# Down-projection weights cast once to bf16 in DRAM and read in reverse order, FFN post-norm sums on VectorE

## The edit

- The loops in the body issue 16 GpSimd DMAs that read each down tile in float32 from DRAM and write it in bf16 to a DRAM buffer `wds`, 8 during the up stage of S0 in layer 0, 8 during the attention of S1 for layer 1. All down tiles are then loaded from `wds` on SyncE's queue without a cast.
- The second half of a down stage goes through the output tiles from 7 down to 0; the last two tiles of the first half (KEEP) stay in SBUF, so that a unit makes 14 loads where it made 16.
- `STAT = "dve"`: in five of the six down stages (not the last) VectorE adds up the squares of the 8 output tiles in PSUM, and one float32 matmul with ones (two instructions) sums over the partitions.
- The modulation matmuls of a part share one PSUM bank, and one VectorE addition per part and condition stands where there were four.
- The gates of the last two chunks of an up stage go to VectorE. The scheduler's cost of a float32 matmul is halved.

```diff
...
 ROPE = "pe"
-STAT = "pe"
+STAT = "dve"
 STATN = "pe"
+KEEP = 2
+SCR = True
 SPLIT = False
...
     rrot = din("rrot", [128, 128]) if ROPE != "dma" else None
+    wds = nc.dram_tensor("wds", [2, 8, 128, NCF * 128], BF16, kind="Internal").ap() if SCR else None
     h_out = dout("h_out", [128, KC, TT])
...
             t = Tile(W, (ncols + 1023) // 1024)
-            P.dma("pool", lambda: w_t[:, t.slot * 1024:t.slot * 1024 + ncols], src, ncols * 512, writes=[t])
+            if isinstance(src, tuple):
+                P.dma("sp", lambda: w_t[:, t.slot * 1024:t.slot * 1024 + ncols], src[0], ncols * 256, reads=[src[1]], writes=[t])
+            else:
+                P.dma("pool", lambda: w_t[:, t.slot * 1024:t.slot * 1024 + ncols], src, ncols * 512, writes=[t])
             return t
+
+        def recast(l, after):
+            for m in range(8):
+                P.dma("pool", wds[l, m], wdn[l, m], NCF * 128 * 768, reads=after(m), writes=[("wds", l, m)])
 
...
             for part in parts:
+                pt_ = Tile(PB, 1)
                 for bi in range(4):
...
                         wf = lambda wt=wt: wv3(wt, 256)
-                    pt_ = Tile(PB, 1)
-
-                    def f(e, wf=wf, pt_=pt_):
+
+                    def f(e, wf=wf, pt_=pt_, bi=bi):
                         w3 = wf()
...
                             for kc in range(KC):
-                                ins = e.matmul(psv(pt_, 2 * j, 2), w3[:, kc, j * 128:(j + 1) * 128],
+                                ins = e.matmul(psv(pt_, 4 * bi + 2 * j, 2), w3[:, kc, j * 128:(j + 1) * 128],
                                                silu_t[:, kc * 2:kc * 2 + 2], start=(kc == 0), stop=(kc == KC - 1))
...
                     P.op("pe", f, reads=wk + ["silu"], writes=[pt_], cost=c_mm(16, 2))
-                    c0 = part * 8 + bi * 2
-                    modb = par[:, P_MODB + l * 48 + c0:P_MODB + l * 48 + c0 + 2]
-                    for v in range(2):
-                        P.op("dve", lambda e, v=v, c0=c0, pt_=pt_, modb=modb: e.tensor_tensor(
-                            out=mv[:, c0:c0 + 2, v], in0=psv(pt_, 0, 4).rearrange("p (c v) -> p c v", v=2)[:, :, v],
-                            in1=modb, op=ALU.add), reads=[pt_, "par"], writes=[("modT", l, part, bi, v)], cost=0.16)
-                    yield
-                mk = [("modT", l, part, bi, v) for bi in range(4) for v in range(2)]
+                    if bi < 3:
+                        yield
+                c0 = part * 8
+                modb = par[:, P_MODB + l * 48 + c0:P_MODB + l * 48 + c0 + 8]
+                for v in range(2):
+                    P.op("dve", lambda e, v=v, c0=c0, pt_=pt_, modb=modb: e.tensor_tensor(
+                        out=mv[:, c0:c0 + 8, v], in0=psv(pt_, 0, 16).rearrange("p (c v) -> p c v", v=2)[:, :, v],
+                        in1=modb, op=ALU.add), reads=[pt_, "par"], writes=[("modT", l, part, v)], cost=0.16)
+                yield
+                mk = [("modT", l, part, v) for v in range(2)]
                 spec = {1: (0, 0, True), 2: (1, 1, False), 4: (2, 2, True), 5: (3, 3, False)}.get(part)
...
         def modk(l, part, v):
-            return [("modT", l, part, bi, v) for bi in range(4)]
+            return [("modT", l, part, v)]
 
...
                 P.op(by, lambda e: e.tensor_tensor(out=fbv(rs), in0=psv(ss), in1=sqv(s), op=ALU.add), reads=[s, ss], writes=[rs], cost=cost)
-                P.op("pe", lambda e: e.matmul(psv(ss), ones32_t[:], fbv(rs), start=True, stop=True), reads=[rs, "ones32"], writes=[ss], cost=c_mm(1, 512, 4))
+                P.op("pe", lambda e: e.matmul(psv(ss), ones32_t[:], fbv(rs), start=True, stop=True), reads=[rs, "ones32"], writes=[ss], cost=c_mm(1, 512, 2))
 
...
 
-            def rstd_and_add(ct, ss, ys, rs):
+            def rstd_and_add(ct, ss, ys, rs, ms):
                 hc0 = U.h0 + ct * 512
...
                 rstd(ss, rs, fbv, 512, D)
-                for m in range(KC):
+                for m in ms:
                     yv, yk = ys[m]
...
                 ss = Tile(PB, 1)
-                ys = []
-                for m in range(KC):
-                    if nk == KC:
-                        if ci == 0:
-                            kept[m] = load_w(wsrc(m), nk * 128)
+                ys = {}
+                back = ci == 1 and nk > KC
+                for mi, m in enumerate(reversed(range(KC)) if back else range(KC)):
+                    if ci == 1 and m in kept:
                         wt = kept[m]
...
                         wt = load_w(wsrc(m), nk * 128)
+                        if nk == KC or m >= KC - KEEP:
+                            kept[m] = wt
                     b = Tile(PA, 1)
...
                         yk = G(c0 + hf * 512, c0 + hf * 512 + 512) + G(c0 + 1024 + hf * 512, c0 + 1024 + hf * 512 + 512)
-                    ys.append((yv, yk))
+                    ys[m] = (yv, yk)
                     P.op("act", lambda e, yv=yv, b=b: e.activation(out=yv(), in_=two(psv(b)), func=AF.Copy),
...
                          reads=[b], writes=[s], cost=c_act(512))
-                    if m == KC - 1:
+                    if mi == KC - 1:
                         rs = Tile(FB, 1)
-                    ones_sum(s, m, ss, rs if m == KC - 1 else None, STAT if nk > KC and not (last and U is PU) else "pe")
+                    ones_sum(s, mi, ss, rs if mi == KC - 1 else None, STAT if nk > KC and not (last and U is PU) else "pe")
                     yield
-                rstd_and_add(ct, ss, ys, rs)
+                rstd_and_add(ct, ss, ys, rs, list(ys))
                 if fix and ct == 0:
...
                              reads=[ev], writes=[ev], cost=c_act(1024), table="silu")
-                P.op(MUL, lambda e, c=c, g=evs[0], p_=evs[1]: e.tensor_tensor(out=a3[:, c, :], in0=evv(g, 0, 1024), in1=evv(p_, 0, 1024), op=ALU.mult),
+                P.op(MUL if c < NCF - 2 else "dve", lambda e, c=c, g=evs[0], p_=evs[1]: e.tensor_tensor(out=a3[:, c, :], in0=evv(g, 0, 1024), in1=evv(p_, 0, 1024), op=ALU.mult),
                      reads=evs, writes=G(c * 1024, (c + 1) * 1024), cost=c_dve(1024) if MUL == "dve" else c_pool(1024))
...
         def ffn_out_gen(U, l):
-            return proj_post_gen(U, l, 3, NCF, lambda m: wdn[l, m], rhs_a, AK, last=(l == 1),
+            return proj_post_gen(U, l, 3, NCF, (lambda m: (wds[l, m], ("wds", l, m))) if SCR else (lambda m: wdn[l, m]), rhs_a, AK, last=(l == 1),
                                  fix={"S0": None, "S1": True}.get(U.name, False), ypos=YP[("ffn%d" % l, U.name)])
...
                 zk = []
-                P.op("pe", lambda e: e.matmul(psv(b), rrot_t[:], evv(Y), start=True, stop=True), reads=[Y, "rrot"], writes=[b], cost=c_mm(1, 512, 4))
+                P.op("pe", lambda e: e.matmul(psv(b), rrot_t[:], evv(Y), start=True, stop=True), reads=[Y, "rrot"], writes=[b], cost=c_mm(1, 512, 2))
             P.op(COS, lambda e: e.tensor_tensor(out=evv(X), in0=evv(Y), in1=tab[:, 0, ct * 512:(ct + 1) * 512], op=ALU.mult),
...
                     P.op("pe", lambda e, db=db, a=acc["P"], st=st: e.matmul(psv(db), ones32_t[:], evv(a), start=st, stop=True),
-                         reads=[acc["P"], "ones32"], writes=[db], cost=c_mm(1, 512, 4))
+                         reads=[acc["P"], "ones32"], writes=[db], cost=c_mm(1, 512, 2))
                 rc = Tile(FB, 1)
...
                              (PU, lambda: norm_gen(S0, 1, 0, 0, by=STATN, split=SPLIT2), [3, 4, 5])):
-            run(weave(ffn_in_gen(U, 0), mod_gen(0 if U is S0 else 1, side), 0.75))
+            g_ = weave(ffn_in_gen(U, 0), mod_gen(0 if U is S0 else 1, side), 0.75)
+            if SCR and U is S0:
+                for i, _ in enumerate(g_):
+                    if i in (3, 5, 7, 9, 11, 13, 15, 17):
+                        m = (i - 3) // 2
+                        P.dma("pool", wds[0, m], wdn[0, m], NCF * 128 * 768, reads=[("ra", 2 * i)], writes=[("wds", 0, m)])
+            else:
+                run(g_)
             run(weave(ffn_out_gen(U, 0), nxt(), 1.3))
...
         run(attn_in_gen(S1, True, True))
-        run(attend_gen(S1))
+        for i, _ in enumerate(attend_gen(S1)):
+            if SCR and i % 11 == 10 and i < 88:
+                m = i // 11
+                P.dma("pool", wds[1, m], wdn[1, m], NCF * 128 * 768, reads=AK(m // 2, m % 2), writes=[("wds", 1, m)])
         run(weave(wo_gen(S1), norm_gen(S0, 1, 0, 0, split=SPLIT), 1.3))
...
```

## The computation

```python
def rms_norm(x, g):
    xf = x.astype(jnp.float32)
    y = xf * lax.rsqrt(jnp.mean(xf * xf, axis=-1, keepdims=True) + EPS)
    return (y * g.astype(jnp.float32)).astype(x.dtype)

def conv_ffn(u, w_up, conv_k, w_down):
    h = dwconv3(u @ w_up, conv_k)          # (B, L, 2*D_FF)
    g, up = jnp.split(h, 2, axis=-1)
    return (jax.nn.silu(g) * up) @ w_down

def gated_residual(h, y, g, gate):
    return h + gate * rms_norm(y, g)
...
        u_lat = modulate_norm(h_lat, norm_ffn_pre[i], s2l, sc2l)
        f_lat = conv_ffn(u_lat, ffn_w_up[i], ffn_conv[i], ffn_w_down[i])
        h_lat = gated_residual(h_lat, f_lat, norm_ffn_post[i], g2l)
```

## Where the time went without the edit

| what | value |
|---|---|
| time, three runs | 2645.8 us median (2643.9 to 2718.1) |
| profiled execution, time | 2642.8 us |
| its span, slowest core (core 4) | 2641.7 us |
| spans of the eight cores | 2621.4 to 2641.7 us |
| PE / DVE / ACT / POOL busy, share of the span | 93% / 65% / 52% / 32% |
| weight DMAs that cast (queue q0) | 205.02 MB written, 46.0% of 16 engines |
| DMAs without a cast (queue q1) | 30.72 MB, 3.6% of 16 engines |
| HBM read, written | 426.03 MB, 14.68 MB |
| down weight loads | 96 of 704.0 KB, 8.0 us from issue to landing |
| h_out stores on SyncE's queue | 48 of 256.0 KB, 10.7 us |

### Its profile

One profiled execution on the slowest core, in us unless ns is written; L12 is line 12 of the kernel. 1 busy time (PEld: TensorE's weight loads), 2 busy tenths in 40 slices (PEclk: granted clock), 3 DMA queues, 4 the chain that ended last, 5 costly groups with the idle time before them and its releaser, 6 DMA issues.

```text
span 2641.7 us, 35955 instructions; the slowest of 8 cores (2621.4 to 2641.7 us)
## 1 busy us (share of the span) xinstructions
PE 2468.5 (93%) x12007; PEld 1109.4 (42%) x12244; DVE 1728.7 (65%) x2084; ACT 1370.6 (52%) x1974; POOL 839.5 (32%) x783
## 2 busy tenths in 40 slices
PE   2999999998999999998999899998999899999997
PEld 1444444443444444444344334443444344444443
DVE  2658576774677476537899789974877467727733
ACT  3343435542345344436798679879744245424432
POOL 1010002341244034313677167720144124303420
PEclk9999999999999999999999999999999999999998
DMA  8756454547765866683020202033344754486457
GB/s 173 151 92 144 80 93 81 88 70 125 127 116 91 142 113 120 107 145 69 17 33 5 29 1 33 1 59 54 55 74 75 138 113 74 83 164 142 77 101 152
DMA packets 72165, 238.06 MB, mean 90 GB/s; under 512 B 7984, under 2 KB 9520, under 8 KB 71984
## 3 DMA queue, kind: packets, MB, share of 16 engines
q0 software_dynamic: 55280, 205.02, 46.0%
q1 hardware_dynamic: 16704, 30.72, 3.6%
HBM read 426.03 MB, written 14.68 MB: 167 GB/s over the span
## 4 chain that ended last, share of the span: by engine, by line
PE 75%; DVE 8%; DMA 7%; issue 6%; ACT 3%; POOL 0%; SPq 0%; DVEq 0%; ACTq 0%; POOLq 0%
PE ps L744 35%; PE ps L674 19%; PE ps L1007 5%; PE ps L1017 5%; DVE ev L836 4%; DMA wsl<-wdn 4%; PE ps L911 4%; PE ps L574 2%; DMA h<-x_in 2%; PE ps L1032 1%; PE ps L1064 1%; PE ps L941 1%; PE ps L957 1%; ACT ev L826 1%; DVE h L642 1%
## 5 line engine op out<-in xcount | busy, mean ns | idle before, releaser
L744 PE MATMUL ps<-u,wsl 128*128 128x512 bf16 x4508 | 1013.3, 380 | 29.5 <-DVE ev L836 21.2
L836 DVE SCALAR_TENSOR_TENSOR ev<-ps,par,ev 128x1023 f32<-128x1023 f32 (+1 forms) x528 | 665.3, 1278 | 211.8 <-ACT zb L830 120.0
L744 PEld LDWEIGHTS ps<-u,wsl 128*128 128x128 bf16 x4608 | 445.1, 98 | 571.9 <-issue 53.8
L674 PE MATMUL ps<-ra,wsl 128*128 128x512 bf16 x2814 | 657.9, 381 | 25.6 <-DMA wsl<-wdn 18.3
L841 POOL TENSOR_TENSOR ra<-ev 128x1024 bf16<-128x1024 f32 x132 | 315.3, 2389 | 415.9 <-DVE ev L836 294.3
L826 ACT ACTIVATE ev<-ps,par 128x1024 f32<-128x1024 f32 x264 | 293.7, 1113 | 296.0 <-PE ps L744 288.9
L674 PEld LDWEIGHTS ps<-ra,wsl 128*128 128x128 bf16 x2880 | 279.5, 98 | 366.6 <-issue 43.9
L1012 ACT ACTIVATE ev<-ps 128x1024 bf16<-128x1024 f32 x336 | 326.4, 1022 | 40.4 <-PE ps L1007 34.1
L1042 POOL TENSOR_TENSOR ev<-ev 128x512 f32<-128x512 f32 x192 | 223.8, 1166 | 56.1 <-ACT ev L1012 30.9
L839 ACT ACTIVATE ev<-ev 128x1024 f32<-128x1024 f32 x132 | 139.5, 1057 | 193.2 <-DVE ev L836 192.1
L636 DVE SCALAR_TENSOR_TENSOR ev<-ev,coef,fb 128x512 f32<-128x512 f32 x106 | 77.1, 764 | 242.4 <-ACT fb L562 242.2
(11 more groups left out here) (102 smaller groups left out, 2106.4 us busy)
## 6 DMA issues: line engine op xcount, KB each, us to landing
wsl<-wup POOLq DMA_DIRECT2D x132, 512.0 KB, 5.9
wsl<-wdn POOLq DMA_DIRECT2D x96, 704.0 KB, 8.0
wsl<-win POOLq DMA_DIRECT2D x24, 768.0 KB, 8.8
wsl<-modw POOLq DMA_DIRECT2D x29, 512.0 KB, 6.4
h<-x_in SPq DMA_DIRECT2D x48, 256.0 KB, 10.0
h_out<-h SPq DMA_DIRECT2D x48, 256.0 KB, 10.7
ra<-modw POOLq DMA_DIRECT2D x19, 512.0 KB, 12.6
wsl<-wqk POOLq DMA_DIRECT2D x30, 256.0 KB, 5.8
```

The lines of the kernel that those rows point to most:

```text
L674: ins = e.matmul(psv(b), w3[:, k, :], rhs_fn(k, ct), start=(k == 0), stop=(k == nk - 1))
L744: ins = e.matmul(psv(T, ct * 512, 512), w3[:, kc, lo:lo + 128], ud[:, kc, ct * 512:(ct + 1) * 512], start=(kc == 0), stop=(kc == KC - 1))
L836: return e.scalar_tensor_tensor(out=dst, in0=src, scalar=fck(j, s, c), in1=dst, op0=ALU.mult, op1=ALU.add)
```

## Measured

Faster: a run takes 0.81% less time than it did.

The kernel takes 2623.88 us after the change (median of 6 runs), 2645.85 us before (median of 6): 22.0 us less, a ratio of 0.9919 with a 95% interval of 0.9903 to 0.9935. The profiled execution's span is 2623.0 us on its slowest core, 2612.1 us on its fastest; before it was 2621.4 to 2641.7 us. Executions in which a die ran at a lowered clock are left out of this ratio, and of the times and ratios of the experiments.

What follows compares the result with a forecast made beforehand. The prediction took TensorE, busy 93% of the span, as the bound. Gains of about 37 us from down-weight waits, sums, squares and clock, less 10 us for float32 sums, gave 27 us: 2619 us, range 2592 to 2646.

Steps and rivals of the forecast that it cites:

- The waits for down weights: In the down stages, TensorE's 18.3 us in 15 waits for down weight DMAs would go, as each load reads half the bytes.
- The smaller engine time per byte: For the down loads, the queue without a cast was read from the table as spending less DMA engine time per byte.
- The sums: In the down stages, 80 bf16 ones matmuls (18.7 us) leave TensorE and ten float32 sums (10.6 us) come, netting 8 us.
- The waits for squares: In the down stages' sums, about half of TensorE's 11.6 us of waits for ScalarE's squares would go.
- The clock: In S0's two down stages, granted clock 0.96 would stay up without the gaps: 7 us, of which 5 counted.
- The charge of 10 us: In the down stages, each float32 sum waits for a chain ending in a VectorE PSUM addition: 1 us each, 10 us lost.
- The casts: The 16 casts run in an up stage and an attention stage, where the DMAs have room, and should cost nothing.
- The feared late first stage: First down stage waits for its copies; 8 casts late by 10 us each give about 2700 us; slower by over 2%: 0.06.

## Afterwards

### Why the prediction was right

The forecast was 2619 us (2592 to 2646), the time 2623.9: the direction and the range held. The main cause is the down weights' copy in bf16. With everything else of the change in place but the loads casting from float32 as before, the kernel took 2656.6 us, 33 us more than the changed kernel and more even than the kernel before; the six down stages took 521.8 us on the median core, with the copy 494.5.

- **The waits for down weights, forecast to vanish (18.3 us).** On the slowest core they went to 7.3 us, 11.0 less, and without the copy they were 30.2 us. The 18.3 us were the largest of the eight cores; the median core went from 12.6 to 7.3. A load landed in 4.4 us instead of 8.0, while TensorE spends 4.97 us on an output tile and its sum (one sum starts at 2608.26 us, the next at 2613.23 us in the kernel before). Loading the same copy through GpSimd's queue, as before, left 24.0 of the 27.3 us of the gain in the down stages: the absence of the cast and half the bytes read make the gain, not the queue. Which of these two counts more was not tried. The smaller engine time per byte, which the forecast read off the queue without a cast, is not the queue's doing either: the same 84 loads took 7.1% of the 16 engines' time on SyncE's queue and 7.5% on GpSimd's. With 16 loads in the old order the down stages took 496.4 us, so the two loads fewer and the reverse order were worth 1.9 us. The Trainium skill (DMA: Bandwidth & Descriptors, "Issuing engines are not separate DMA queues") says that DMAs started by ScalarE, SyncE or GpSimd run on the same 16 DMA engines, and that starting them on several engines saves only the time to issue them. The 3.3 us that the queue was worth here are small, as that would have it; whether they are issue time no run here shows.
- **The sums, forecast to net 8 us.** With the sums alone back on TensorE the down stages took 502.4 us in place of 494.5: 7.9 us. They seem to pay only where the loads don't hold TensorE: with casting loads and the sums on VectorE these stages took 521.8 us, hardly less than the 523.0 us of the kernel before. That run had the kept tiles and the reverse order too, so what the sums alone would do with casting loads is not shown. The two gains were added in the forecast as if each stood alone; no run shows the second without the first. And the up stages were 4.3 us shorter with the sums on TensorE (970.6 for 974.9), so part of the 7.9 us seems to be given back there; why was not followed up.
- **The waits for squares, forecast to halve from 11.6 us.** They fell to 5.0 us: right in size. The forecast named no cause, and the runs don't single one out: they fell to 6.1 us with the sums on TensorE and the copy in place, and to 5.2 us with the sums on VectorE and casting loads.
- **The clock, forecast to give 5 us.** On the slowest core the granted clock in both down stages of S0 went from 0.96 to 1.00, and back to 0.96 when the loads cast again. In one of them it stood at 0.50, which is 1.2 GHz, right behind a wait of 4.94 us for weights. A clock of 0.96 over 90.6 and 90.8 us is some 7 us, a little more than forecast.
- **The charge of 10 us for float32 sums that wait for VectorE was wrong.** TensorE's idle time before them was 0.0 us in 20 instructions: the order has other matmuls ahead of the sum while VectorE adds, as in this stretch of the changed kernel. Each takes 0.86 us, not the 1.06 us of the line view's busy time:

```profile
644.66 6.42 PE L687 MATMUL ps<-ra,wsl 128*128 128x512 bf16 x28
650.91 1.02 PE L596 MATMUL ps<-fb,ones 128*128 128x512 f32 x2
651.77 8.58 PE L687 MATMUL ps<-ra,wsl 128*128 128x512 bf16 x38
```

The sum starts at 650.91 us, the next matmul at 651.77 us. A bf16 sum in the kernel before takes 0.21 us in the same measure (2590.74 to 2590.95 us):

```profile
2590.74 0.38 PE L574 MATMUL ps<-sq,ones 128*128 128x512 bf16 x1
2590.95 2.54 PE L674 MATMUL ps<-ra,wsl 128*128 128x512 bf16 x11
```

- **What the forecast left out.** The changed modulation, whose four blocks of a part now share a PSUM bank, delays the start by 10.5 us on the median core: putting its blocks back in banks of their own ended the start at 183.4 us in place of 194.4. And halving the scheduler's estimate of a float32 matmul cost 4.8 us in the attention of S1, which came back in full (278.7 to 273.9 us) when the estimate alone was put back. The trace sides with the old estimate of four bf16 matmuls, as four times 0.21 us is 0.84 us. The Trainium skill (FP8 and Floating Point Precision, "TensorE Precision Notes") says that true float32 takes four passes through the array. The 0.86 us beside 0.21 us agree. The up stages grew by 2.9 us on the median core as well; the gates moved to VectorE lie there, and no run tried them alone.
- **The casts, forecast to be free.** They were: the up stage with eight of them on the slowest core of each profile took 163.4 us (163.6 before), and the attention of S1 kept its 273.9 us with them once the estimate was right. The feared late first stage didn't come; a cast landed in 6.8 us.

So the mechanism held, but that the number came out within 5 us was in part luck, by errors that offset: 10 us charged for a wait that didn't exist, against some 15 us at places that the prediction had not costed. The down stages themselves were forecast at 37 us of gain, and gave 35.4 us on the slowest core, 28.5 us on the median one. On the slowest core that is 18.8 us less idle time of TensorE, mostly the 11.0 for weights and 6.6 for squares, and 16.6 us less busy time, about what the sums (8) and the clock (7) make together.

### What to carry to other kernels

When weights are read several times in a stage where TensorE waits for them, a cast done once into DRAM, placed where the DMAs idle, is worth more than fewer loads or another queue: here 24 of the 27 us between casting loads and the copy, beside 3 for the queue and 2 for the fewer loads. Fix the limit first and then take work off TensorE, for no gain showed in the run whose loads were late, though TensorE had 8 us of sums less to do there. And cost the small edits too: sharing a PSUM bank until a whole group has landed, or a changed estimate in a list scheduler, moved stages by 10 and 5 us that the edit was not about.

### What was not expected of the hardware

The cores of the kernel before differed in their down stages by 13.9 us (515.8 to 529.7) with the same program, and with the copy by 4.6 us (493.5 to 498.1); with casting loads it was 15.9 us again (516.1 to 532.0). As the slowest core sets the time, a part of the gain is this narrowing: the slowest core's span fell by 18.7 us, the median core's by 14.1 us (2629.9 to 2615.8). A plain load of the same 704 KB by the same GpSimd queue landed in 4.9 us where the casting one took 8.0.
